# A decoder step on one core: the place of the norm's sums and of two low parts at the start of the feed-forward stage, and of a first weight at the start of the odd mixer

## The edit

On TensorE the sums of the feed-forward norm move from the seventh tile of plain unit 0 to the start of plain unit 1. On ScalarE the roundings of operands 2 and 3 stay ahead of the last square, those of operands 4 and 5 move behind it, and the eight scalings (`gain_all`) for the sums T1 to T4 move from between the squares to behind all of them. On GpSimd the last square's addition moves ahead of the low parts of operands 2 and 3, and the low part of T4 moves behind those of three more operands (`P5g`, `P1u`, `P7u`). At the end of layer 0 the rounding of the odd mixer's first weight moves ahead of the square of tile 6, and its low part moves ahead of that square's addition.

```diff
             def plain(op, unit_, half, low=None):
                 r = take(op)
+                if unit_ == 1 and half == 0:
+                    norm_sum(pe, k)
                 for j in range(KT // 2):
                     t = half * KT // 2 + j
                     if low is not None:
-                        if t == KT - 2:
-                            norm_sum(pe, k)
                         pe.wait_ge(q_hi, k * KT + t + 1)
...
             for t in range(KT):
                 if t == KT - 1:
-                    for op in range(2, 6):
+                    for op in range(2, 4):
                         operand_hi(act, layer, op)
                 square_and_scale(act, k, t)
-                if t == 3:
-                    if layer == 0:
-                        act.wait_ge(state_free, 32 * DN_H + 1)
-                    else:
-                        act.wait_ge(ret_free, 32 * RET_H + 1)
-                        act.wait_ge(rows_sent, 16 * 8)
-                for done in ((), (), (), (0,), (1, 2), (3, 4), (5, 6), (7,))[t]:
-                    gain_all(done)
+            if layer == 0:
+                act.wait_ge(state_free, 32 * DN_H + 1)
+            else:
+                act.wait_ge(ret_free, 32 * RET_H + 1)
+                act.wait_ge(rows_sent, 16 * 8)
+            for t in range(KT):
+                gain_all(t)
+            for op in range(4, 6):
+                operand_hi(act, layer, op)
             norm_scalar(act, k, late=True)
...
-                finish(act, k + 1, m)
                 if layer == 0 and m == KT - 2:
                     multiplied_by(act, 0, feed.down(len(WIDTHS) - 1, 5, 1))
                     split_hi(act, "odd_kq", 0, 0, first=True)
+                finish(act, k + 1, m)
+                if layer == 0 and m == KT - 2:
                     multiplied_by(act, 0, feed.down(len(WIDTHS) - 1, 6, 1))
                     split_hi(act, "odd_kq", 0, 1, first=True)
...
             for t in range(KT):
-                if t == KT - 1:
-                    own(2, 4)
                 if t < POOLED[k]:
                     add_square(pool, k, t)
+            own(2, 4)
             p5, p4 = feed.at["round", 0, "P5g"], feed.at["round", 0, "P4g"]
             own(4, PLAIN_OPERANDS)
             t_low(1)
-            own(PLAIN_OPERANDS, p5)
+            own(PLAIN_OPERANDS, p4)
             t_low(4)
-            own(p5, p4)
             last = feed.down(len(WIDTHS) - 1, 4, 0)
             own(p4, last)
             for m in range(KT):
+                if layer == 0 and m == KT - 2:
+                    split_lo(pool, "odd_kq", 0, 0)
                 if m < POOLED[k + 1]:
                     add_square(pool, k + 1, m)
                 own(last + 2 * m, min(last + 2 * m + 2, feed.total))
                 if layer == 0 and m == KT - 2:
-                    split_lo(pool, "odd_kq", 0, 0)
                     split_lo(pool, "odd_kq", 0, 1)
```

## The computation

```python
def rmsnorm(x, g):
    xf = x.astype(F32)
    y = xf * lax.rsqrt(jnp.mean(xf * xf, axis=-1, keepdims=True) + EPS)
    return (y * g.astype(F32)).astype(x.dtype)
...
        x = x + y.astype(x.dtype)
        h = rmsnorm(x, w['norm_ffn'][i])
        f = (jax.nn.silu(h @ w['ffn_w_gate'][i]) * (h @ w['ffn_w_up'][i])) @ w['ffn_w_down'][i]
        x = x + f.astype(x.dtype)
```

## Where the time went without the edit

| | us |
|---|---|
| median of three runs (lowest to highest) | 1812.95 (1812.23 to 1818.29) |
| the profiled execution | 1811.28 |
| its span | 1809.5 |
| TensorE busy in it | 1735.5 (96%) |
| GpSimd busy | 993.4 (55%) |
| VectorE busy | 1028.4 (57%) |
| ScalarE busy | 770.0 (43%) |

### Its profile

The page is one execution under the profiler, slowest core; times in us unless marked ns, Lnnn a source line. Parts: engine busy times, 40 slices in busy tenths (PEclk is TensorE's granted clock), DMA queues, the critical chain, the costliest instruction groups (busy, mean ns, idle before and its releaser), DMA issues.

```text
span 1809.5 us, 33292 instructions
## 1 busy us (share of the span) xinstructions
PE 1735.5 (96%) x12839; PEld 1675.3 (93%) x12839; DVE 1028.4 (57%) x1394; ACT 770.0 (43%) x1229; POOL 993.4 (55%) x1119
## 2 busy tenths in 40 slices
PE   8999998998899999999999999999997999999998
PEld 6898998987899999999999999999996999999998
DVE  3545554545874585575463464455357774784673
ACT  4626253343653354354343244234336552453453
POOL 3544435444986687584443443343345985686663
PEclk9999999988999999999999999999999999999999
DMA  5113121221223234222341442342242233224222
GB/s 157 48 36 83 46 71 46 71 59 49 59 82 117 65 88 117 59 85 79 111 124 57 124 123 66 103 128 91 85 137 77 68 99 92 82 82 117 59 82 77
DMA packets 254342, 154.03 MB, mean 85 GB/s; under 512 B 5136, under 2 KB 246549, under 8 KB 254240
## 3 DMA queue, kind: packets, MB, share of 16 engines
q1 hardware_dynamic: 239888, 140.25, 26.9%
q10 hardware_dynamic: 14352, 12.39, 2.0%
HBM read 138.26 MB, written 14.36 MB: 84 GB/s over the span
## 4 chain that ended last, share of the span: by engine, by line
PE 31%; issue 18%; POOL 14%; DVE 10%; DMA 4%; ACT 2%; POOLq 0%; DVEq 0%; ACTq 0%; SPq 0%
PE acc L562 19%; POOL ring_lo L554 9%; PE acc L913 7%; DVE w_sum L1198 4%; POOL ring_lo L806 3%; PE mx L913 3%; DMA raw<-in_ffn_w_up 2%; DMA raw<-in_ffn_w_gate 2%; DVE raw L1198 1%; PE mx L2221 1%; POOL t_lo L1133 1%; DVE ring_lo L801 1%; DVE h_raw L1273 1%; DVE h_raw L1267 1%; POOL ring_lo L1690 1%
## 5 line engine op out<-in xcount | busy, mean ns | idle before, releaser
L554 POOL TENSOR_TENSOR ring_lo<-raw,ring_hi 128x256 fp32r<-128x256 f32 x372 | 291.5, 816 | 412.2 <-ACT ring_hi L546 412.2
L806 POOL TENSOR_TENSOR ring_lo<-raw,ring_hi 128x256 fp32r<-128x256 f32 (+1 forms) x432 | 394.5, 939 | 121.4 <-ACT ring_hi L793 120.2
L562 PE MATMUL acc<-xn_hi,ring_hi 128*128 128x288 f32 x1328 | 309.2, 315 | 9.1 <-DVE x L1284 2.6
L562 PE MATMUL acc<-xn_hi,ring_lo 128*128 128x288 f32 x1328 | 286.9, 298 | 0.0
L562 PE MATMUL acc<-xn_lo,ring_hi 128*128 128x288 f32 x1328 | 286.3, 297 | 0.0
L793 ACT ACTIVATE ring_hi<-raw 128x512 fp32r<-128x512 f32 (+1 forms) x272 | 163.7, 612 | 209.6 <-PE acc L562 124.9
L562 PEld LDWEIGHTS acc<-xn_hi,ring_hi 128*128 128x128 f32 x1328 | 215.4, 192 | 25.0 <-issue 11.7
L562 PEld LDWEIGHTS acc<-xn_lo,ring_hi 128*128 128x128 f32 x1328 | 216.6, 191 | 0.0
L562 PEld LDWEIGHTS acc<-xn_hi,ring_lo 128*128 128x128 f32 x1328 | 215.9, 191 | 0.0
L806 POOL TENSOR_TENSOR ring_lo<-w_sum,ring_hi 128x256 fp32r<-128x256 f32 x160 | 150.0, 959 | 68.2 <-ACT ring_hi L793 68.2
L546 ACT ACTIVATE ring_hi<-raw 128x1024 fp32r<-128x1024 f32 x101 | 106.3, 1055 | 165.0 <-PE acc L562 164.4
(11 more groups left out here) (396 smaller groups left out, 3880.9 us busy)
## 6 DMA issues: line engine op xcount, KB each, us to landing
raw<-in_odd_w_in SPq DMA_DIRECT2D x48, 512.0 KB, 4.0
raw<-in_ffn_w_gate SPq DMA_DIRECT2D x44, 512.0 KB, 3.8
raw<-in_ffn_w_up SPq DMA_DIRECT2D x44, 512.0 KB, 3.8
raw<-in_ffn_w_down SPq DMA_DIRECT2D x32, 512.0 KB, 4.0
raw<-in_even_w_in SPq DMA_DIRECT2D x29, 512.0 KB, 4.1
r_s<-in_state_ret SPq DMA_DIRECT2D x8, 1024.0 KB, 5.4
raw<-in_odd_w_out SPq DMA_DIRECT2D x16, 512.0 KB, 3.8
out<-r_s ACTq DMA_DIRECT2D x8, 1024.0 KB, 4.2
```

The source lines that it names most:

```text
L554: ins = nc.gpsimd.tensor_tensor(w_lo[:, d, piece], raw[:, s, piece], w_hi[:, d, piece].bitcast(F32), ALU.subtract)
L562: ins = nc.tensor.matmul(out, w, mv[:, tokens], start=first and n == 0, stop=last and n == 2)
L806: ins = nc.gpsimd.tensor_tensor(ring_lo[:, r, piece], src[:, piece], ring_hi[:, r, piece].bitcast(F32), ALU.subtract)
```

## Forecast, written ahead of the run

GpSimd was taken to limit what TensorE keeps in the feed-forward stages. The terms 3.5 + 4 + 3.5 = 11 us were taken as 10, giving 1803 us, range 1797.5 to 1808.5.

## Timing with the edit

The edit saved 0.57% of the run time.

| | before | after |
|---|---|---|
| median (lowest to highest), us | 1814.24 (1812.23 to 1822.78), 6 runs | 1806.14 (1803.15 to 1813.36), 6 runs |
| ratio to before | | 0.9943, 95% interval 0.9916 to 0.9971 |
| the profiled execution, us | 1811.28 | 1813.36 |
| its span, us | 1809.5 | 1811.5 |

What follows compares the result with a forecast made beforehand.

Steps and rivals of the forecast that it cites:

- three places: First feed-forward stage, second feed-forward stage and odd mixer: gains of 3.5, 4 and 3.5 us, 11 us in sum.
- The start of the odd mixer: Odd mixer: first weight's low part ends near 855.5, TensorE goes straight on, sums start near 862.4; gain 3.5 us.
- The first feed-forward stage: First feed-forward stage: unit 1 starts 4.4 us earlier, TensorE runs into GpSimd, about 3.5 us are kept at P6u.
- something is likely to be given back in the first rounds, I take 10: First rounds: part of the summed gain of 11 us is lost, so 10 us is forecast.
- The second feed-forward stage: Second feed-forward stage: same gain, from waits of 4.18 us for sums and 0.90 at P5g; GpSimd limits it to about 4.
- The way to a slower kernel that was named: ScalarE's roundings of operands 4 and 5 reach GpSimd 3 us late in both feed-forward stages, TensorE follows: about 1818 us.

## Looking back

### Why the prediction was right, and which of its terms was not

The prediction was 1803 us, within 1797.5 to 1808.5, for a gain of 10 us from three places. Measured were 1806.14 us, 8.1 us less than before by the medians, 0.57% (0.3% to 0.8%) by the ratio, and 8.26 us by the stages of the two traces behind the even mixer. Part of this nearness is luck: 1.58 of the 8.26 us come from a place that the forecast did not name, and the three that it named gave 6.68.

**Main cause of the gain.** Lists were reordered so that TensorE's next operands come earlier. The start of the odd mixer takes 7.49 us instead of 10.31, and 7.50 with this part alone. In the two feed-forward stages TensorE ends round 0 3.03 and 2.00 us earlier, and the stages are 1.25 and 2.61 us shorter in the profiled runs. For the first stage that is more than the spread: with VectorE's order as before, it took 401.30 to 402.47 us in the three traces with the lists of ScalarE and GpSimd as before, and 400.53 to 400.86 in the three with the change, whole or but for one entry. For the second it is not: 401.66 to 405.36 against 400.72 to 403.96.

**The start of the odd mixer: right, by 0.7 us too large.** Forecast were 3.5 us from the first weight's low part being ready before TensorE is, measured 2.82, and 2.81 with this part alone put into the kernel before (7.50 us). The wait of 2.65 us is gone. The first weight's low part came when forecast, 3.0 us before the stage's last residual addition. What was sized too small is GpSimd's list behind it, up to the last addition of squares: two additions of 1.71 and 1.92 us, where they had taken 1.45 and 1.41 before, and a second low part of 3.85 us. So TensorE still waits 0.70 us for the sums.

**The first feed-forward stage: the mechanism and its size were right up to round 0, what lasts was too large.** The forecast said that unit 1 would start about 4.4 us earlier, that TensorE would then run into GpSimd, and that it would keep 3.5 us by P6u, owing to the low part of T4 that now stands behind three operands needed sooner. Counted from the mixer's end, the products of unit 1 start at 8.16 us instead of 12.39 (4.23 earlier), P6u at 44.35 instead of 47.57 (3.22), and round 0 ends at 49.47 instead of 52.50 (3.03). That the wait for the sums was not itself the cost is shown by the run with only the sums moved on TensorE: ScalarE's copy at the end of round 0 came after 53.07 us against 53.06, and the time was no shorter (ratio 1.0018, 0.9990 to 1.0045). That GpSimd's order was, is shown by putting the low part of T4 back in the changed kernel: P5g's low part then ended at 38.53 us instead of 35.08, P5g started 0.15 us behind it, and 2.15 us of the 3.03 went. Of the whole stage that was nothing: 400.53 us against 400.59.

The step that failed is "something is likely to be given back in the first rounds, I take 10", 1 us for all stages: in the first stage alone 1.78 of TensorE's 3.03 us were given back. The forecast looked at TensorE and GpSimd. But in the rounds VectorE's list and the load of the next up weights form a loop, 24.0 to 24.2 us in the first stage after the change and 23.6 to 23.7 before it, longer than TensorE's 22.3 us of products, and ScalarE's copies for TensorE come late in it: seven waits, 4.50 us together, against five and 3.04 before. With that loop shortened to 22.68 us by moving one low part on VectorE, the waits fell to 0.61 us with the change and 1.10 without it, and the gain of round 0 lasted: TensorE was 1.62 us ahead there, and the whole first stage was 2.24 us shorter. Why the loop itself takes 22.8 us in one stage and over 24 in another was not settled; its pieces on VectorE vary in length, as told below.

The new wait of 2.10 us at P6g, for the copy by ScalarE of the sum of round 0's first product, which the forecast did not have, is not the reason. With this copy made earlier the wait fell to 0.47 us, but P6u started at 44.30 us and not before, now behind GpSimd's low parts.

**The second feed-forward stage: smaller than forecast.** About 4 us were forecast; TensorE's products of unit 1 start 3.76 us earlier, P6u 2.69 and the end of round 0 comes 2.00 earlier. The wait of 4.18 us for the sums went, but unit 0 is paced by VectorE's low parts of the activations, as before the change (0.59, 0.87 and 0.87 us), now with a fourth wait of 0.86 us, and TensorE did the sums at a lower granted clock (1.47 us for what takes 1.13 in the first stage). In round 0 short waits for GpSimd's low parts follow, 0.16 to 0.40 us. How much lasts behind round 0 stays open: the whole stage took 405.36 us before and 402.75 after, but 403.15 in the run with only the odd mixer's part, whose feed-forward program was that of before. With VectorE's loop shortened in both, 1.70 us lasted.

**Also unforeseen, and in the forecast's favour:** the odd mixer itself was 1.58 us shorter. In the trace of before the granted clock is 0.83 from 1370 to 1380 us, in that of after 1.00 over the same work. All three traces without the part at the odd mixer show such a drop there and 521.2 to 521.4 us; of five with it, four do not and have 519.8 to 519.9 us, and one does (521.3 us). Whether the part prevents the drop was not settled.

The way to a slower kernel that was named, operands 4 and 5 reaching GpSimd late behind eight scalings, did not come: GpSimd ran the twelve pieces of low parts of operands 2 to 7 without a pause, in 16.66 us.

### What to carry to other kernels

A wait of the busiest engine is worth only what the next limit leaves of it: here removing 2.7 and 4.2 us of TensorE's waits alone brought nothing by the end of the first round, and reordering the list of the engine that feeds it as well brought 3.03 and 2.00 us there. Then follow the gain to the end of the stage: a loop of loads, sums and low parts that is a little longer than the work of the main engine can take a lead back, and shows as many short waits rather than one long one. Compare stage lengths, not ends, where the untouched part of two traces differs by more than the change is worth, and take the marks from the engine whose lead is meant: ScalarE's copy stood 0.0 to 1.6 us behind the product that it copies.

### What the runs showed of the hardware

The even mixer, untouched, took 456.51 us in one trace and 466.85 in the other at mean granted clocks of 0.96 and 0.94 up to 440 us; that is as much as the whole change brings.

GpSimd's pace went with VectorE's load. One 128x256 low part took 1.54 us (12.31/8) from 464.95 on before, where VectorE was busy 4.90 of the 5 us from 470 to 475, and 0.71 us (2.82/4) at 495.87, where it was busy 1.45 of 5. So moving the addition of 1.91 us out of GpSimd's chain gained only half of it: the twelve pieces of operands 2 to 7 took 16.66 us after and 3.44 + 12.31 = 15.75 before. VectorE's pace went with GpSimd's load in turn: in the trace of after its 128x512 low part took 1.28 us at 527.85, where GpSimd was busy throughout, and 0.69 us at 539.39, where GpSimd was idle. Such pieces make up VectorE's loop in the rounds. The Trainium skill, GPSIMD Engine Reference, Specifications, says that GpSimd shares its interfaces to the on-chip memory with VectorE, and that an instruction of VectorE with two inputs there contends with it. These rows agree: both kinds of low part read two inputs, and each took about twice as long beside the other.
